# Gate products of a two-mixer decoder layer as seven block products in place of eight

### What does this kernel compute?

```python
h = rms_norm(x, g_norm[l]) * (1.0 + scale) + shift
proj = h @ w_in[l]
xa, va, oa, za, ia, fa, qa, ka, vat, zb, ga, gb = jnp.split(proj, split_at, axis=-1)
...
y_m = (h_m * jax.nn.silu(za)) @ w_out_mlstm[l]
...
y_a = (o_a * jax.nn.silu(zb)) @ w_out_attn[l]

merged = jax.nn.sigmoid(ga) * y_m + jax.nn.sigmoid(gb) * y_a
x = x + gate * (merged @ w_out[l])
return rms_norm(x, g_final)
```

### Which lines change?

For column blocks 1 to 7 the two gates of a block form one product: the weights are a 2 x 2 arrangement of blocks (two halves of the 1024-deep sum, two gates of 128 channels), `h` one of 2 x 2 blocks (two halves of the sum, two halves of the tokens). Seven products of sums of blocks take the place of the eight products of blocks. The sums of blocks of `h` are made once by VectorE (`t1` inside the last head, the others behind it), the sums of weight blocks by GpSimd for each `p`, and the high parts of weights by ScalarE. The results are put together by VectorE with seven additions per block. Column block 0 stays as it was. All gates come before all branches, so all sigmoids are kept (`sig_c`). `merge_groups` of the last head runs on VectorE behind the additions of `p = 1`, and the store of its result stands between the weight loads of `p = 2` and `p = 3`. The weights of the output projection are loaded and split in the branch part, one tile per block. The diff, cut:

```diff
+                    if i == HEADS - 1:
+                        for q in range(2):
+                            ks = slice(2 * q, 2 * q + 2)
+                            t1 = T["sums"][1][2][:, ks, :]
+                            step(v.tensor_tensor(t1, h_hi[:, ks, HALF:].bitcast(F32), h_hi[:, ks, 0:HALF].bitcast(F32), ALU.subtract))
+                            step(v.tensor_tensor(t1, t1, h_lo[:, ks, HALF:].bitcast(F32), ALU.add))
...
-        merge_groups(HEADS - 1)
+        T["shared"]["merge_groups"] = merge_groups
...
+PRODUCTS = 7
+SPLIT0, PROJ0 = 2 + MERGE0, 4 + 2 * MERGE0
+def products_of(p):
+    return (1, 5, 6, 2, 7, 4, 3) if p == 1 else (7, 5, 6, 4, 1, 3, 2)
+def at_product(p, j):
+    return PRODUCTS * (p - 1) + products_of(p).index(j)
+def weight_slot(o):
+    last = PRODUCTS * (KT - 1)
+    return o % 4 if o < last - 4 else (o - last + 5) % 2 if o >= last - 4 else 0
+def added_part(p, name):
+    order_ = ("u2", "u4", "c11", "c22", "v", "c21", "c12") if p == 1 else ("u2", "u4", "c22", "v", "c21", "c12", "c11")
+    return PRODUCTS * (p - 1) + order_.index(name) + 1
+def um_at(m):
+    return m if m < 2 else 2 * m
+def ua_at(m):
+    return m + 2 if m < 2 else 2 * m + 1
...
+    t3_hi, t3_lo, t3_raw = h_lo[:, 0:KH, RIGHT], h_hi[:, 0:KH, RIGHT], h_raw[:, 0:KH, RIGHT]
+    factors = {1: (h_hi[:, 0:KH, LEFT], h_lo[:, 0:KH, LEFT]), 2: (h_hi[:, KH:, LEFT], h_lo[:, KH:, LEFT]),
+               3: (h_hi[:, KH:, RIGHT], h_lo[:, KH:, RIGHT]), 4: (t4_hi[:], t4_lo[:]), 5: (t1_hi[:], t1_lo[:]),
+               6: (t2_hi[:], t2_lo[:]), 7: (t3_hi, t3_lo)}
...
+    quarter = {(r, c): raw[:, r, c * HALF:(c + 1) * HALF] for r in range(2) for c in range(2)}
+    source = {1: quarter[0, 0], 2: quarter[0, 1], 3: x_sum[:], 4: quarter[1, 1], 5: x_sum[:], 6: x_sum[:], 7: quarter[1, 0]}
...
+        def load_pair(p):
+            for c in (1, 0):
+                sp.wait_ge(s_split, 1 + max(at_product(p - 1, j) for j in ((1, 3, 2), (7, 4))[c]))
+                sp.dma_start(raw[:, c, :], a["w_all"][Q0 + 2 * p + c]).then_inc(w_in[c], 16)
...
+        load_pair(2)
+        sp.wait_ge(T["ua_done"], HEADS + 1)
+        sp.dma_start(ua_d[HEADS - 1], T["mixing"]["szb"][:]).then_inc(ua_out, 16)
+        for p in range(3, KT):
+            load_pair(p)
...
+            if k % KH == 0:
+                sp.wait_ge(gprod, 1 + at_product(KT - 1, (5, 6)[k // KH]))
+            sp.dma_start(b_raw[k], um_d[k // 2, k % 2]).then_inc(tile_in[k], 16)
...
+        for p in range(1, KT):
+            pool.wait_ge(w_in[1], 16 * (Q0 // 2 + p + 1))
+            pool.wait_ge(w_in[0], 16 * (Q0 // 2 + p + 1))
...
+            base = sums_made(p)
+            for j in products_of(p):
+                o = at_product(p, j)
+                if j == products_of(p)[0]:
+                    if p > 1:
+                        pool.wait_ge(s_split, 1 + at_product(p - 1, 3))
+                    combine(x_sum[:], quarter[1, 0], quarter[1, 1], add)
+                    pool.wait_ge(s_added, base + 1)
+                    combine(quarter[1, 0], quarter[0, 0], quarter[1, 0], sub)
+                if j == 6:
+                    pool.wait_ge(s_split, 1 + at_product(p, 5))
+                    combine(x_sum[:], x_sum[:], quarter[0, 0], sub)
+                if j == 3:
+                    pool.wait_ge(s_split, 1 + at_product(p, 6))
+                    combine(x_sum[:], quarter[0, 1], x_sum[:], sub)
+                at = weight_slot(o)
+                pool.wait_ge(s_high, o + 1)
+                if j in (3, 5, 6, 7):
+                    pool.wait_ge(s_added, base + {5: 1, 7: 2, 6: 3, 3: 4}[j])
+                nc.gpsimd.tensor_tensor(wlo4[:, at, :], source[j], whi4[:, at, :].bitcast(F32), sub).then_inc(s_split, 1)
...
+        def product(p, j):
+            o = at_product(p, j)
+            bank_free(o)
+            to = bank(p, j)
+            pe.wait_ge(s_split, o + 1)
+            if p == 1 and j in sum_of:
+                pe.wait_ge(t_lo_done, 2 * sum_of[j] + 2)
+            hi, lo = factors[j]
+            at = weight_slot(o)
+            for k in range(KH):
+                cols = slice(k * P, (k + 1) * P)
+                mm = three_pass(t_, to, whi4[:, at, cols], wlo4[:, at, cols], hi[:, k, :], lo[:, k, :],
+                                k == 0, k == KH - 1)
+            mm.then_inc(gprod, 1)
...
+        for h in (1, 0):
             for j in range(2):
...
+                first_pair(j, h)
+        for p in range(1, KT):
+            for j in products_of(p):
+                product(p, j)
+        branch(um_at(0), 0, 0, KT, 0)
+        branch(um_at(1), 1, 0, KT, 0)
+        branch(ua_at(0), 0, KT, HEADS, 2)
+        branch(ua_at(1), 1, KT, HEADS, 2)
+        for m in range(2, KT):
+            branch(um_at(m), m, 0, KT, 0)
+            branch(ua_at(m), m, KT, HEADS, 2)
...
+        def weight_high(p, j):
+            o = at_product(p, j)
+            if o < 4:
+                act.wait_ge(proj, PROJ0 + 3 + o // 2)
+            else:
+                freed = max(e for e in range(o) if weight_slot(e) == weight_slot(o))
+                act.wait_ge(gprod, freed + 1)
+            if j in (3, 5, 6, 7):
+                act.wait_ge(s_added, sums_made(p) + {5: 1, 7: 2, 6: 3, 3: 4}[j])
+            else:
+                act.wait_ge(w_in[j == 4], 16 * (Q0 // 2 + p + 1))
+            A(whi4[:, weight_slot(o), :], source[j], ACT.Copy).then_inc(s_high, 1)
+        def keep_first(p):
+            if p == 2:
+                act.wait_ge(ua_out, 16 * HEADS + 16)
+                act.wait_ge(acc_out, 16)
+            act.wait_ge(gprod, 1 + at_product(p, 1))
+            A(sig[p][:, 0, LEFT], bank(p, 1), ACT.Copy).then_inc(first_kept, 1)
...
+        order_ = [(p, j) for p in range(1, KT) for j in products_of(p)]
+        for o, (p, j) in enumerate(order_):
+            if j == 1:
+                keep_first(p)
+            if p == KT - 1:
+                if j == 6:
+                    weight_high(p, 1)
+                if j == 4:
+                    weight_high(p, 3)
+                    split_high(0)
+                    split_high(1)
+                if j == 1:
+                    weight_high(p, 2)
+                    branch_high(0)
+                    for k in range(2, KT):
+                        split_high(k)
+            elif o + 4 < len(order_) - 3:
+                weight_high(*order_[o + 4])
+            if o and order_[o - 1][0] == p and j == products_of(p)[1] and p > 1:
+                sigmoids(p - 1)
+        branch_high(1)
+        sigmoids(KT - 1)
+        for k in range(KT, KB):
+            split_high(k)
+        branch_high(2)
+        for k in range(2):
...
+        def plus(p, name, out, x, j):
+            dve.wait_ge(gprod, 1 + at_product(p, j))
+            dve.wait_ge(part_added, added_part(p, name) - 1)
+            v.tensor_tensor(out, x, bank(p, j), add).then_inc(part_added, 1)
...
+        sum_raw(t2_raw, [(f(h_hi[:, KH:, RIGHT]), t1_raw, sub), (f(h_lo[:, KH:, RIGHT]), add)])
+        for q in range(2):
+            dve.wait_ge(um_out[q], 16 * HEADS + 16)
+        sum_raw(t4_raw, [(f(h_hi[:, KH:, LEFT]), t2_raw, sub), (f(h_lo[:, KH:, LEFT]), add)])
+        sum_low(1, t1_hi, t1_lo, t1_raw)
+        sum_low(2, t2_hi, t2_lo, t2_raw)
+        dve.wait_ge(proj, PROJ0 + 2)
+        sum_raw(t3_raw, [(f(h_hi[:, KH:, RIGHT]), f(t3_lo), sub), (f(t3_hi), sub), (f(h_lo[:, KH:, RIGHT]), add)])
+        sum_low(3, t3_hi, t3_lo, t3_raw)
+        sum_low(4, t4_hi, t4_lo, t4_raw)
+        for p in range(1, KT):
+            first_sums(p)
+            if p == 1:
+                upper_left(p)
+            lower_half(p)
+            if p == KT - 1:
+                split_low(0)
+                split_low(1)
+            upper_right(p)
+            if p == 1:
+                T["shared"]["merge_groups"](HEADS - 1)
+            else:
+                upper_left(p)
+            if p == KT - 1:
+                split_low(2)
+                split_low(3)
+        for k in range(4, KB):
+            split_low(k)
+        for k in range(2):
+            out_low(k)
+        for m in range(KT):
+            merge_tile(m)
+            if m + 2 < KT:
+                out_low(m + 2)
```

More of the change, by code:

```diff
@@ L62, with __init__ @@
 class Steps:
-    def __init__(self, eng, sem, turn=0, per_turn=0):
-        self.eng, self.sem, self.base, self.per, self.n = eng, sem, turn * per_turn, per_turn, 0
+    def __init__(self, eng, sem):
+        self.eng, self.sem, self.n = eng, sem, 0
     def __call__(self, ins):
@@ L71, in __call__ @@
         ins.then_inc(self.sem, 1)
-        self.eng.wait_ge(self.sem, self.base + self.n)
-    def end(self):
-        assert not self.per or self.n == self.per, self.n
+        self.eng.wait_ge(self.sem, self.n)
 def order(ap, g, lo=0, n=S):
@@ L141, in build @@
                 xc_lo = sb("xc_lo", [P, 2, S], F32R, inner)
+            with ExitStack() as inner:
+                wo_b, wo_b_raw = split_in_place(sb, inner, "wo_b", [P, 2, 2, S])
```

(216 more changed lines are left out.)

203 lines of the change are left out of this document (94 added, 109 removed).

### What does the profiler show before the change?

One profiled execution on the slowest core, in us unless ns is written; L12 is line 12 of the kernel. 1 busy time (PEld: TensorE's weight loads), 2 busy tenths in 40 slices (PEclk: granted clock), 3 DMA queues, 4 the chain that ended last, 5 costly groups with the idle time before them and its releaser, 6 DMA issues.

```text
span 1461.3 us, 18449 instructions
## 1 busy us (share of the span) xinstructions
PE 1424.7 (97%) x7481; PEld 1224.1 (84%) x7481; DVE 755.9 (52%) x1276; ACT 503.3 (34%) x881; POOL 369.4 (25%) x187
## 2 busy tenths in 40 slices
PE   2999999999999999999999999999999999999997
PEld 2798888889888888988888898888888888888885
DVE  5777467457466845635574554557473111112665
ACT  6465323533422353342335334323441000001243
POOL 3032111122111112211111221111154333443551
PEclk9999999999999999999999999999999999999998
DMA  7412011042211115211101421011172122113433
GB/s 289 156 58 63 31 43 30 30 145 72 88 65 44 44 36 159 74 32 41 30 29 32 144 73 44 30 30 40 34 272 89 65 65 65 65 65 152 155 131 114
DMA packets 50811, 117.78 MB, mean 81 GB/s; under 512 B 20640, under 2 KB 20768, under 8 KB 50724
## 3 DMA queue, kind: packets, MB, share of 16 engines
q1 hardware_dynamic: 46776, 104.01, 21.4%
q10 hardware_dynamic: 2832, 8.53, 1.7%
q0 software_dynamic: 1120, 4.06, 0.9%
HBM read 101.16 MB, written 15.43 MB: 80 GB/s over the span
## 4 chain that ended last, share of the span: by engine, by line
PE 97%; ACT 1%; DMA 1%; DVE 0%; SPq 0%; issue 0%; DVEq 0%; ACTq 0%
PE banks L448 27%; PE banks L446 27%; PE banks L447 27%; PE banks L731 2%; PE banks L721 2%; PE banks L682 2%; PE banks L688 2%; PE banks L740 1%; PE banks L669 1%; PE banks L680 1%; PE banks L432 1%; PE banks L433 1%; PE banks L437 1%; PE banks L709 1%; DMA raw_lo<-in_x 1%; PE banks L698 1%
## 5 line engine op out<-in xcount | busy, mean ns | idle before, releaser
L446 PE MATMUL banks<-h_hi,whi 128*128 128x512 f32 x1120 | 446.2, 398 | 0.0
L448 PE MATMUL banks<-h_hi,wlo 128*128 128x512 f32 x1120 | 437.3, 390 | 0.0
L447 PE MATMUL banks<-h_lo,whi 128*128 128x512 f32 x1120 | 436.2, 389 | 0.0
L586 POOL TENSOR_TENSOR wlo<-wraw,whi 128x1024 fp32r<-128x1024 f32 x75 | 191.5, 2554 | 852.5 <-ACT whi L811 852.5
L448 PEld LDWEIGHTS banks<-h_hi,wlo 128*128 128x128 f32 x1120 | 210.2, 188 | 44.8
L447 PEld LDWEIGHTS banks<-h_lo,whi 128*128 128x128 f32 x1120 | 210.7, 188 | 41.5
L446 PEld LDWEIGHTS banks<-h_hi,whi 128*128 128x128 f32 x1120 | 210.5, 188 | 40.8
L446 PE MATMUL banks<-whi,h_hi 128*128 128x256 f32 x480 | 135.8, 283 | 0.0
L448 PE MATMUL banks<-whi,h_lo 128*128 128x256 f32 x480 | 135.8, 283 | 0.0
L447 PE MATMUL banks<-wlo,h_hi 128*128 128x256 f32 x480 | 135.8, 283 | 0.0
L1451 DVE TENSOR_TENSOR num<-qa,banks 128x512 f32<-128x512 f32 x16 | 11.0, 688 | 184.5 <-PE banks L448 175.5
(11 more groups left out here) (264 smaller groups left out, 2260.4 us busy)
## 6 DMA issues: line engine op xcount, KB each, us to landing
wraw<-in_w_all SPq DMA_DIRECT2D x100, 512.0 KB, 3.5
s_wada<-in_w_ada_cols SPq DMA_DIRECT2D x16, 512.0 KB, 5.0
raw_lo<-in_x SPq DMA_DIRECT2D x8, 512.0 KB, 9.4
qm<-group_weights SPq DMA_DIRECT2D x8, 512.0 KB, 6.7
mlstm_branch<-xc SPq DMA_DIRECT2D x8, 512.0 KB, 8.7
part<-in_w_ada_gate SPq DMA_DIRECT2D x16, 256.0 KB, 3.7
b_raw<-mlstm_branch SPq DMA_DIRECT2D x8, 512.0 KB, 6.7
merged<-num ACTq DMA_DIRECT2D x8, 512.0 KB, 2.6
```

The source lines that it names most:

```text
L446: t_.matmul(out, w_hi, x_hi, start=first, stop=False)
L447: t_.matmul(out, w_hi, x_lo, start=False, stop=False)
L448: return t_.matmul(out, w_lo, x_hi, start=False, stop=last)
L586: nc.gpsimd.tensor_tensor(wlo[:, hi, :], wraw[:, q % 2, :], whi[:, hi, :].bitcast(F32), ALU.subtract).then_inc(w_split, 1)
```

### What were the times without the change?

| quantity | value |
|---|---|
| time, median of 3 runs | 1463.95 us (1463.64 to 1464.46) |
| the profiled execution: its own time, and its span | 1463.46 us, 1461.3 us |
| TensorE busy | 97% of the span, 7481 matmuls |
| VectorE, ScalarE, GpSimd busy | 52%, 34%, 25% |
| the chain that ended last | TensorE 97%, ScalarE 1%, DMA 1% |
| TensorE idle between 60 us and 1430 us | 0 us |
| granted clock of the execution | 0.996 |

### What happened to the run time?

Run time went up by 2.0%.

The changed kernel takes 1494.63 us (median of 4 runs, 1492.64 to 1495.57) against 1464.03 us before (median of 4): 2.05% slower, ratio 1.0205, 95% interval 1.0193 to 1.0217. The profiled execution took 1495.55 us, its span is 1493.7 us.

A forecast was written before the change was run, and what follows sets the result against it. TensorE was taken to bound the merge stage, busy all the time at full clock. 1463.95 - 18.9 (saved matmuls) + 2 + 8 + 4 + 0.9 (waits) = 1460 us, range 1451 to 1468 in 8 of 10 cases.

The forecast's parts named there:

- seven products save 84 matmuls: Gate blocks 1 to 7: 84 matmuls per block instead of 96, saving 18.9 us, all on the path.
- the boundaries of five gate blocks cost 2 us in all: Block changes: weight turn-around about 10.8 us, as much as the four products left; 0.4 us waiting for each of five.
- The prediction's own terms, 2, 3.5 and 4.5 us: Boundary turn-around: last split 2 us after the third product, load 3.5 us, sums, copy and split 4.5 us.
- block 3 waits 8 us once: Block 3's weight loads stand behind the store needing merge_groups; TensorE waits about 8 us, once.
- the sums of `h` just make it: Sums of blocks of h were to be ready just in time, with 0.9 us for delays.
- the low parts of the branch tiles: VectorE makes six at 1.5 us behind the last gate addition, TensorE eats one in 0.7 us; about 4 us waiting.
- every wait costs its own length: The forecast sum added waits of 2, 8, 4 and 0.9 us, with no term for a lower clock.
- The strongest way to slower: Boundary turn-around misses by 2 us in each of five blocks and sums of h by 3 us, ending at 1470 us.

### Why was the prediction wrong?

The prediction was 1460 us with 1451 to 1468 and a gain forecast; the kernel took 1494.63 us, 30.6 us slower than before. The main cause of the outcome is that TensorE, which never waited in this part before, now waits for operands that other engines have to make first, 34.6 us in all, and that its matmuls around those waits take 15.9 us longer, some 11 us of it at half the clock behind them. With the sums of `h` blocks left out the kernel took 1480.05 us (14.6 us less), with the weight loads of six gate blocks left out 1475.73 us (18.9 us less), with both left out and the halves of the first gates in the old order 1460.35 us (34.3 us less), which is below the 1464.27 us of the kernel before in the same runs.

- That seven products save 84 matmuls, 18.9 us of TensorE's time: right. The kernel runs 7397 matmuls against 7481, and in the run with sums and loads left out a matmul takes about 227 ns, nearly the 225 ns of before.
- That the boundaries of five gate blocks cost 2 us in all, because the turn-around of the weight buffer about equals four products: wrong. TensorE waited 9.6 us at the starts of blocks 2, 4, 5, 6 and 7, and 1.6 us inside block 2. The step that failed is the place of the last split, put about 2 us behind TensorE's third product: in block 4 it ended 4.8 us behind it (1183.93 against 1179.15 us), and the whole way to the next block took 13.4 us against 10.9 us for four products. (The prediction's own terms, 2, 3.5 and 4.5 us, add up to 10.0 and not to the 10.8 us that it gives.) The pace is set by GpSimd's chain with ScalarE's copies in it: 14.45 us of splits and sums in order, 3.79 us for the load that starts only behind the last of them, 2.66 us of sums and 0.80 us of handover, 21.7 us a block against TensorE's 18.9. Over blocks 3 to 7 the starts are 21.5 to 21.7 us apart. I had noted the 14 us of work and the load as two facts, and had not put them in one ring. Without the loads the waits at the five starts vanished.
- That block 3 waits 8 us once because its load stands behind `merge_groups` (VectorE's closing of the last head's attention) and its store: the wait was 5.24 us, but the reason was another. `merge_groups` ended at 1133.8 us; the last weight split of block 2 ended only at 1140.86 us, the block's second load was issued at 1140.89 us, and the sum on the new data began at 1144.52 us. It is the same ring, longer that time since GpSimd's splits took 2.2 to 3.1 us instead of 1.3 while VectorE ran `merge_groups`. This term and the one before were 10 us together, and leaving out the loads gave 18.9 us; of the wait at block 3 it left 1.2 us.
- That the sums of `h` just make it, 0.9 us: wrong, and the largest miss of one term. TensorE waited 8.4 us for them in block 1, and left out they gave 14.6 us. The prediction has no working for this term. The trace shows three things that made them late: VectorE waits 5.11 us for the store of the last head's output, whose buffer the fourth sum takes; its operations are slower beside GpSimd (four of them took 9.00 us, 2.25 us each, against 1.22 us alone); and ScalarE, in its fixed order, copies the next weights only after the sums' high parts (weights ready at 1106.3 us where the third sum's low part was ready by 1103.1). No run separates the three.
- The start of the gates came 3.8 us late, which I had not seen. The right half of the first gates now comes first and needs the last `zb` copy (the attention's output gate), which ScalarE makes behind the softmax weights of the last head. With all sums of `h` gone the wait stayed (3.9 us); with the left half first it went, for one of 1.7 us on a weight split. Moving the first sum out of the last head did not help either (1497.79 us).
- That the low parts of the branch tiles (the operands of the products behind the gates) cost 4 us: right, 4.4 us; the half clock behind it was not in the sum, some 3 us.
- That every wait costs its own length: wrong. The prediction had 15 us of waits and nothing for the clock. Behind the 8.4 us wait twelve matmuls came 0.43 us apart and not 0.23; the granted clock of that 10 us window was 0.58. The Trainium skill, "TensorE: Matmul & The Clock Gate", Part 1, says that the half rate is the array's default state and that activity releases it, so that idle gaps bring it back. By that rule these traces agree in the direction: the granted clock was 1.00 from 60 to 1430 us in the kernel before, which has no hole there. But not every wait brought the half clock: behind those of 0.62 to 1.57 us and one of 2.32 us no series of such matmuls came. No run here takes the half clock away with the waits left in, so its share is read from the traces alone.
- The strongest way to slower, 1470 us, had the two right terms (turn-around 2 us more in each of five blocks, sums of `h` 3 us late) but both too small and without the clock.

What is not settled: how much of the 34.3 us of the run with both left out is due to the order of the halves (the two single gains make 33.5 us), and why the setup, ahead of all changes, ended up to 1.6 us later in some of these programs. Two ways to shorten the ring were not tried either. GpSimd waits for both loads of a block although its first sum reads only the half that is loaded first, and ScalarE takes four sigmoids ahead of the last weight copy. An estimate from the trace is 1.3 us for each (one sum of 1.29 us, one idle time of 1.31 us), out of the 2.8 us that the ring is too long.

### What carries over to other kernels?

When TensorE gives up work and other engines prepare its operands instead, add up each preparing engine's whole ring, from its first operation on a tile through the handovers to other engines and the reload of that tile to its first operation on the next, and compare that with TensorE's new, shorter time; an engine that is 75% busy on average can still be too late in a ring that also holds a load. Take off the critical path only what the ring leaves: here an eighth of the matmul work of seven blocks (18.9 us) met a ring of 21.7 us where 18.9 us were wanted. And price a wait of a saturated TensorE above its length, since the matmuls behind it may run at half the clock.

### What did the runs show of the hardware?

- Half clock behind waits: in the changed kernel, after waits of 3.8, 8.4, 3.55, 5.24 and 2.41 us 7 to 12 matmuls of 512 columns came 0.43 us apart (the lower of the clock's two levels, 1.2 GHz, against 0.23 us at 2.4 GHz); after waits of 0.66, 1.57, 0.62 and 2.32 us no series of them did, and 13 did behind the three waits at the change to the branches (0.48, 1.56 and 2.35 us, close together). The length of the wait alone does not decide: with the sums of `h` left out 7 came behind waits of 2.12 and of 2.20 us and no series of them behind one of 2.41 us, and with the first sum moved behind the last head none behind one of 2.52 us. In a part paced by another engine's ring the half clock costs nothing more: block 3 began at half clock and block 4 waited 0.66 us, block 4 began at full clock and block 5 waited 2.41 us, and the two blocks took 21.6 and 21.7 us.
- VectorE and GpSimd slow each other: VectorE's SBUF additions of 1024 columns took 1.22 us alone and 2.2 us beside GpSimd, GpSimd's of 512 columns 1.29 us alone and 2.2 to 3.1 us beside `merge_groups`, while VectorE's additions from PSUM stayed at 0.69 us. The Trainium skill, "SBUF — State Buffer", section "SBUF: two separate sides", has VectorE operations with two SBUF inputs and GpSimd's operations take turns on one shared pair of ports, each for the whole instruction; the traces agree in that it is these that stretch and not those with an input from PSUM.
